# Bounds-checked expert gathers and a new order of the cores in an eight-core decoder trunk

### What does this kernel compute?

```python
def peer_channel_mixer(h, w_q, sub_keys, u, v):
    ...   # top 16 of each half of the keys, then top 16 of the sums, for each of 8 heads
    def token_block(args):
        xb, idx, g = args
        act = jnp.einsum('cd,ced->ce', xb, u[idx])
        a = g * jax.nn.gelu(act, approximate=False)
        return jnp.einsum('ce,ced->cd', a, v[idx])
```

### Which lines change?

Two columns of numbers come with the inputs, for each row 0 or 32768: the first marks rows of the far tile without a token, the second marks own rows that the core does not return. They are added to the expert indices. Every gather gets `bounds_check=LAST_ROW, oob_is_err=False`, so that rows with an index beyond 16383 are left out of it. The row buffers are cleared once ahead of the first gather. The list CORES is in another order: cores 0 to 7 now have blocks 0, 3, 1, 3, 2, 3, 2, 3.

```diff
+NO_ROW = 32768.0
+LAST_ROW = NKEY * NKEY - 1
...
-CORES = ((0, 0, 1), (1, 0, 1), (2, 0, 2), (2, 1, 2), (3, 0, 4), (3, 1, 4), (3, 2, 4), (3, 3, 4))
+CORES = ((0, 0, 1), (3, 0, 4), (1, 0, 1), (3, 1, 4), (2, 0, 2), (3, 2, 4), (2, 1, 2), (3, 3, 4))
...
+                sp.dma_start(self.skips[:], a["skips"]).then_inc(skips_landed.sem, 16)
...
+            def clear(pool):
+                pool.wait_ge(Far.turned.sem, Far.turned.base + 2)
+                pool.memset(Far.rows[:], 0.0).then_inc(Far.cleared.sem, 1)
...
                 pool.indirect_dma_start(Far.row(n), None, table,
-                                        bass.IndirectOffsetOnAxis(Far.index[:, s:s + 1], 0)).then_inc(Far.landed[n % FAR_ROWS].sem, 16)
+                                        bass.IndirectOffsetOnAxis(Far.index[:, s:s + 1], 0),
+                                        bounds_check=LAST_ROW, oob_is_err=False).then_inc(Far.landed[n % FAR_ROWS].sem, 16)
...
+                    pool.memset(rows[:], 0.0).then_inc(cleared.sem, 1)
+                    pool.wait_ge(cleared.sem, cleared.base + 1)
                     for n, (kind, s) in enumerate(order):
...
                         pool.indirect_dma_start(rows[:, n % ROWS_HELD, :], None, u_rows if kind == "u" else v_rows,
-                                                bass.IndirectOffsetOnAxis(index[:, s:s + 1], 0)).then_inc(landed[n % ROWS_HELD].sem, 16)
+                                                bass.IndirectOffsetOnAxis(index[:, s:s + 1], 0),
+                                                bounds_check=LAST_ROW, oob_is_err=False).then_inc(landed[n % ROWS_HELD].sem, 16)
...
+                        if g == 0:
+                            dve.wait_ge(self.counter("skips_landed").sem, 16)
+                        ch.link(dve, dve.tensor_scalar(picks[:, 1, slots], picks[:, 1, slots], self.skips[:, 1:2], None, ALU.add))
...
-                        dve.tensor_copy(far.index[:], far.acts[:]).then_inc(far.indexed.sem, 1)
+                        dve.wait_ge(self.counter("skips_landed").sem, 16)
+                        dve.tensor_scalar(far.index[:], far.acts[:], self.skips[:, 0:1], None, ALU.add).then_inc(far.indexed.sem, 1)
...
+def skipped_rows(core):
+
+    tokens = token_rows(core)
+    _, residue, step = CORES[core]
+    far = np.tile(tokens[NEAR:KEYS] < 0, P // FAR)
+    own = np.arange(P) % step != residue
+    return np.stack([far, own], axis=1).astype(np.float32) * np.float32(NO_ROW)
```

More of the change, by code:

```diff
@@ L150, in __init__ @@
         self.square_sums = self.tensor("square_sums", [P, CONV.n])
+        self.skips = self.tensor("skips", [P, 2])
         self.acts = nc.dram_tensor("expert_acts", (NKEY, P, NEAR), F32, kind="Internal").ap()
@@ L296, in setup @@
         gains_landed = self.counter("gains_landed")
+        skips_landed = self.counter("skips_landed")
         self.x_landed = [self.counter(f"x_landed{tile}") for tile in CONV.tiles]
@@ L701, in far_tensors @@
             landed = [self.counter(f"far_row_landed{r}") for r in range(FAR_ROWS)]
-            indexed, dotted, weighed, summed, gelued = (
-                self.counter(n) for n in ("far_indexed", "far_dotted", "far_weighed", "far_summed", "far_gelu"))
+            indexed, dotted, weighed, summed, gelued, turned, cleared = (
+                self.counter(n) for n in ("far_indexed", "far_dotted", "far_weighed", "far_summed", "far_gelu", "far_turned", "far_cleared"))
             def row(n):
                 return Far.rows[:, n % FAR_ROWS, :]
+            def clear(pool):
+                pool.wait_ge(Far.turned.sem, Far.turned.base + 2)
+                pool.memset(Far.rows[:], 0.0).then_inc(Far.cleared.sem, 1)
             def fetch(pool, n, table):
@@ L710, in fetch @@
                     pool.wait_ge(Far.indexed.sem, Far.indexed.base + 1)
+                    pool.wait_ge(Far.cleared.sem, Far.cleared.base + 1)
                 before = n - FAR_ROWS
@@ L749, in close @@
                     r.base += 16 * len(range(n, 2 * FAR_PICKS, FAR_ROWS))
-                for s, n in ((Far.indexed, 1), (Far.dotted, FAR_PICKS), (Far.weighed, 1), (Far.summed, FAR_PICKS), (Far.gelued, 1)):
+                for s, n in ((Far.indexed, 1), (Far.dotted, FAR_PICKS), (Far.weighed, 1), (Far.summed, FAR_PICKS), (Far.gelued, 1),
+                             (Far.cleared, 1)):
                     s.base += n
@@ L866, in expert_rows @@
         located, added, turned, made = (c(n) for n in ("places_located", "rows_added", "own_rows_turned", "own_rows_made"))
-        keys_sem, asked, asked_out, scored, scored_out, lessened = (
-            c(n) for n in ("keys_landed", "queries_done", "queries_out", "scores_done", "scores_out", "gates_less_max"))
+        keys_sem, asked, asked_out, scored, scored_out, lessened, cleared = (
+            c(n) for n in ("keys_landed", "queries_done", "queries_out", "scores_done", "scores_out", "gates_less_max", "rows_cleared"))
         LAG = 2
@@ L1111, in expert_rows @@
                          (located, groups), (added, 2), (turned, 2), (made, 2), (lessened, groups), (keys_sem, 16),
-                         (asked, PH), (asked_out, PH), (scored, PH), (scored_out, PH)):
+                         (asked, PH), (asked_out, PH), (scored, PH), (scored_out, PH), (cleared, 1)):
                 s.base += n
@@ L1273, in store_gates @@
                                       gt[:, g % 2].rearrange("p i t -> p (i t)")).then_inc(g_stored[g % 2].sem, 16)
+                    far.clear(pool)
                     for k in range(total):
@@ L2488 @@
             "masks": window_masks(core),
+            "skips": skipped_rows(core),
         })
```

### Where does the old version spend its time?

How to read it: one execution, slowest core, us unless ns; L and a number is a source line. 1 busy time by engine, 2 the same in 40 slices (tenths; PEclk the granted TensorE clock), 3 DMA queues, 4 the chain that set the end, 5 groups by cost and what they waited for, 6 DMA issues and landing times. The chain is left out here.

```text
span 1955.8 us, 23556 instructions; the slowest of 8 cores (1903.8 to 1955.8 us)
## 1 busy us (share of the span) xinstructions
PE 1317.0 (67%) x9146; PEld 1233.7 (63%) x9146; DVE 1379.0 (71%) x2435; ACT 660.8 (34%) x868; POOL 676.4 (35%) x505
## 2 busy tenths in 40 slices
PE   5999988899898994986988899887777000000003
PEld 5987988899898994986988899655557000000003
DVE  2465777888787873665676666666965888888777
ACT  4234433333685751332333233434453000000003
POOL 0000044555343440232333332000022767777770
PEclk9999999999998996998988999998898555555556
DMA  6325349999798998999999997333627999999993
GB/s 216 108 86 172 130 147 270 271 277 294 233 287 271 304 280 243 300 294 271 283 297 311 299 283 251 116 112 116 214 97 234 326 323 329 315 325 325 327 338 124
DMA packets 127807, 479.21 MB, mean 245 GB/s; under 512 B 12880, under 2 KB 47312, under 8 KB 101840
## 3 DMA queue, kind: packets, MB, share of 16 engines
q1 hardware_dynamic: 66128, 242.80, 38.7%
q0 software_dynamic: 61568, 234.91, 38.2%
HBM read 443.59 MB, written 34.08 MB: 244 GB/s over the span
## 5 line engine op out<-in xcount | busy, mean ns | idle before, releaser
L265 DVE TENSOR_TENSOR w_lo<-raw,w_hi 128x2048 fp32r<-128x2048 f32 x133 | 313.3, 2355 | 175.7 <-ACT w_hi L257 141.5
L257 ACT ACTIVATE w_hi<-raw 128x2048 fp32r<-128x2048 f32 x133 | 253.8, 1909 | 256.5 <-DMA raw<-in_peer_v 167.4
L289 PE MATMUL acc_pu<-h_hi_p,w_lo 128*128 128x256 f32 (+1 forms) x1152 | 336.9, 292 | 0.0
L410 PE MATMUL acc_e<-ident,xn_e 128*128 128x128 f32 x32 | 6.9, 404 | 427.7 <-DVE xn_e L392 427.7
L410 PEld LDWEIGHTS acc_e<-ident,xn_e 128*128 128x128 f32 x32 | 6.2, 218 | 428.8 <-DVE xn_e L392 428.8
L287 PE MATMUL acc_pu<-h_hi_p,w_hi 128*128 128x256 f32 (+1 forms) x768 | 231.2, 301 | 39.6 <-DVE w_lo L265 39.6
L287 PE MATMUL y<-a_hi,w_hi 128*128 128x256 f32 x688 | 205.6, 299 | 65.9 <-DVE w_lo L265 43.3
L717 POOL DMA_INDIRECT far_expert_row<-in_peer_v,far_index x64 | 131.6, 2056 | 328.9 <-DVE x_rest L745 273.3
L289 PEld LDWEIGHTS acc_pu<-h_hi_p,w_lo 128*128 128x128 f32 x1152 | 228.6, 198 | 0.0
L288 PE MATMUL acc_pu<-h_lo_p,w_hi 128*128 128x256 f32 (+1 forms) x768 | 227.0, 296 | 0.0
L288 PE MATMUL y<-a_lo,w_hi 128*128 128x256 f32 x688 | 204.1, 297 | 0.0
(11 more groups left out here) (420 smaller groups left out, 3318.0 us busy)
## 6 DMA issues: line engine op xcount, KB each, us to landing
raw<-in_peer_u SPq DMA_DIRECT2D x64, 1024.0 KB, 11.2
raw<-in_peer_v SPq DMA_DIRECT2D x64, 1024.0 KB, 22.0
raw<-in_peer_wq SPq DMA_DIRECT2D x16, 1024.0 KB, 6.1
expert_acts<-acts_ring POOLq DMA_DIRECT2D x64, 256.0 KB, 12.6
expert_gates<-sub POOLq DMA_DIRECT2D x8, 2048.0 KB, 18.8
sub<-expert_acts SPq DMA_DIRECT2D x15, 1024.0 KB, 22.9
a_gate<-expert_gates SPq DMA_DIRECT2D x15, 1024.0 KB, 31.8
raw<-in_a_w_in SPq DMA_DIRECT2D x12, 1024.0 KB, 7.2
```

The lines of the kernel that those rows point to most:

```text
L257: act.activation(self.hi(k), self.raw[:, c % RAW, :], ACT.Copy).then_inc(self.hi_ready, 1)
L265: eng.tensor_tensor(self.lo(k), self.raw[:, c % RAW, :], self.hi(k).bitcast(F32), ALU.subtract).then_inc(self.lo_of[c][0], 1)
L289: return pe.matmul(out, llo, rhi, start=False, stop=last)
L410: last = pe.transpose(bank[k][:, m * P:(m + 1) * P], xn[:, at + m, k * P:(k + 1) * P], self.ident[:])
```

### How long did it take before?

| | |
|---|---|
| measured times, us | 1945.65, 1946.74, 1954.55 (median 1946.74) |
| profiled execution: span of the slowest core, us | 1955.8 (cores 1903.8 to 1955.8) |
| TensorE / VectorE busy, us | 1317.0 (67%) / 1379.0 (71%) |
| GpSimd / ScalarE busy, us | 676.4 (35%) / 660.8 (34%) |
| moved by the slowest core's DMA engines | 479.21 MB, 245 GB/s mean |
| of that, queue of the gathers and of GpSimd's stores | 234.91 MB, 38.2% of the engines' time |

### Did it help?

Change in run time: -1.7%.

The changed kernel took 1916.89 us (median of 4 runs, 1913.6 to 1920.46) against 1946.83 us (4 runs, 1945.65 to 1954.55): ratio 0.983, interval 0.980 to 0.987. It was forecast faster, at 1882 us.

A forecast was written before the change was run, and what follows sets the result against it. Gathers were taken to bound the second layer, VectorE close behind. Core 6's 1928.7 less 50 gives 1879 us, core 0 again about 1879; with small terms said to cancel, the forecast was 1882 us, range 1848 to 1924.

The forecast's parts named there:

- a second gain, in the second layer of all cores: Second layer's row gathers: about 50 us less on cores 4 to 7, and the same 50 on core 0.
- The row stage (the second layer's 256 gathers and the work on them) is bound by transfers, VectorE close behind.: Second layer: gathers bound it, core 0's DMA engines 98% busy at 323 GB/s, VectorE busy 83.1 of 100 us.
- A core that fetches all its rows gains because its neighbour asks for less.: Second layer, blocks 0 and 1: shared memory limits, taken as likelier; if their own DMA engines do, end about 1920 us.
- Then VectorE sets the stage, and about 50 of the 64 us go.: Second layer: of VectorE's idle time before its dot products, 63.8 us ended with a landing u row; about 50 go.
- Core 6 ends at 1879.: Core 6, standing for cores 4 to 7, keeps its first layer's far rows: 1928.7 - 50 = 1879 us.
- small terms: Clears and added index operations cost some us; measured times lie 1 to 10 us below the profiled span; these cancel.
- In the first layer the far gathers only share the transfers, and core 0 loses its lag of 27 us there.: First layer: TensorE busy 568.69 of 680 us; without far rows core 0 loses its 27 us lag behind core 6.
- The bounds check may lengthen the gathers.: GpSimd's second-layer gathers, 1135 to 1217 ns: at 1.8 us each, 256 take 461 us where the stage has about 415.
- The slower kernel: Strongest way to lose: gathers of 1.8 us each, kernel ending near 1990 us; chance of slower 0.06.

### Why was the prediction right in direction and range, and 35 us too low?

The main cause of the measured 30 us is the first layer of blocks 0 and 1. Core 0 ended last before (1955.8 us) and gathered 128 times rows for far tokens that it does not have. Without them it begins the second layer's row gathers at 1412.4 instead of 1498.7 us and ends at 1872.2 us. With only these far rows left out the kernel took 1915 and 1927 us against 1941.5 before; with the far rows fetched and only the rows left out that a core does not return, it took 1935 and 1938 against 1933.3. The forecast of 1882 us counted on a second gain, in the second layer of all cores; on core 6, which now ends last, it was 7 us instead of 50, and that is most of why it was 35 us too low.

*The row stage (the second layer's 256 gathers and the work on them) is bound by transfers, VectorE close behind.* Right for the kernel before: with VectorE's token rows and sums moved to PSUM there, the gathers' waits for VectorE fell from 62 to 5 us on core 0 and the kernel's time did not move (ratio 1.002, 0.996 to 1.008), at 98% DMA and 325 GB/s.

*A core that fetches all its rows gains because its neighbour asks for less.* The mechanism was right, and it did not reach the time. With the token rows and sums in PSUM core 0 moved 325 GB/s beside a neighbour that fetched all rows, and 388 GB/s beside one of block 3 that fetched a quarter. In the changed kernel itself it moved 327 GB/s at a DMA share of 0.92, and its stage stayed (423 to 426 us): GpSimd was full there, with 80.80 us of gathers and 64 gaps of 0.30 us in 100 us. With the order of the cores put back, blocks 0 and 1 moved 316 to 328 GB/s side by side and still ended first of all, at 1840 us.

*Then VectorE sets the stage, and about 50 of the 64 us go.* This is the step that failed. Once the transfers were light, GpSimd set the stage. The stage of core 6, which fetches half its rows and now ends last, went from 431 to 424 us, with DMA 58% and VectorE 84% busy. Its 256 gathers ran back to back: 0.99 us each, 0.30 us between them, and 0.355 us of waiting until the VectorE operation under way, with two inputs in SBUF, had ended; 421 us in all. The prediction gave GpSimd a part only if the bounds check made each gather 1.8 us long, and left the gaps out even there. In the window that it read, GpSimd was busy 72.70 of 100 us with 61 gathers; with 61 gaps of 0.30 us, 91 of the 100 us were taken. With VectorE's token rows and sums in PSUM the waits fell from 91 to about 4 us on core 6. Against the kernel that leaves out only rows that are not returned, on the same chip, the stage fell from 431 to 384 us on core 6, and from 413 to 359 us on core 0, whose neighbour runs at another time there: here the 50 us that were forecast appear. The two cores of block 3 (a quarter of the rows) beside block 2 did gain what was forecast without PSUM: core 5 went from 439 to 371 us with VectorE 96% busy. Its gathers ran back to back too, but waited only 0.18 us each. Why theirs meet VectorE's operations at better moments than block 2's was not tried.

*Core 6 ends at 1879.* It ended at 1912.0: 10 us came from an earlier start and 7 from the stage, not 50. The 10 us may be chance: in five profiles of kernels whose first layer is the same on core 6, it began the stage at 1435 to 1464 us. (The core had block 3 before and has block 2 now; before, every core fetched all rows, so the stages compare.) The clear of the row buffers cost nothing here: it took 10.3 us on GpSimd and was over 29 us before the first gather. The added 3 us of small terms leaned on times below the profiled span; in the changed kernel the time of the profiled run, 1913.8 us, lies above its span of 1912.0.

*In the first layer the far gathers only share the transfers, and core 0 loses its lag of 27 us there.* Right in kind, too small: it begins the stage 86 us earlier, so that it left the path entirely and the cores of block 2 took over as the slowest. The far gathers did more than share: ScalarE waited 245 us for the `v` weight chunks beside them and 21 us once their rows were left out, and with only the other rows left out 219 us.

*The bounds check may lengthen the gathers.* It does by little: the shortest gather went from 932 to 986 ns, and was 984 to 989 ns in every kernel that had the check; that is worth 256 x 0.054 = 14 us on a core that GpSimd holds. The slower kernel that gathers of 1.8 us each would have made did not come.

### What carries over to other kernels?

Before transfers are cut, write down the cycle of the engine that issues them as issue gap + shortest duration + waits; if that sum, times the count, is near the stage, cutting bytes brings little there. Where a gather is longer than its shortest sibling, look in the timeline for the VectorE operation that ends a fixed time before it does, and if that operation has two SBUF inputs, try one in PSUM: here that took the waits from 91 to 4 us. When work is uneven over cores, ask first which core ends last and what it does that its result does not need. And where small transfers run beside large ones, look at how long the engine that uses the large ones waits for them, not only at how busy TensorE is.

### What did the runs show of the hardware?

Left-out rows still cost a packet each. The page of the changed kernel, core 6:

```profile
DMA packets 127954, 412.20 MB, mean 216 GB/s; under 512 B 29408, under 2 KB 63840, under 8 KB 101984
...
q1 hardware_dynamic: 66272, 242.81, 38.0%
q0 software_dynamic: 61568, 167.87, 28.4%
```

The count stayed (127807 before on core 0, and 61568 in `q0`, the gathers' queue, before and after), and packets under 512 B rose from 12880 to 29408; that is 16528, about the 256 x 64 rows left out. That queue's bytes fell from 234.91 to 167.87 MB.

Two cores side by side share what they can read. Beside a neighbour that also fetched all rows core 0 moved 323 GB/s before, 316 in the changed kernel with the old order, and 325 with the PSUM operands in the kernel before; with the PSUM operands in the changed kernel it moved 388 GB/s beside a neighbour that took 99. The Trainium skill, "DMA: Bandwidth & Descriptors", section "Bandwidth", says that with both cores of a pair streaming each gets about half of the memory's rate, about 358 GB/s; these runs agree in kind and lie about 10% lower.
